# A head's choice in three pieces, and another order of ScalarE's and VectorE's work on tile 2's one-hots

**Profile.** How to read it: one execution, slowest core, us unless ns; L and a number is a source line. 1 busy time by engine, 2 the same in 40 slices (tenths; PEclk the granted TensorE clock), 3 DMA queues, 4 the chain that set the end, 5 groups by cost and what they waited for, 6 DMA issues and landing times.

```text
span 2780.2 us, 24763 instructions
## 1 busy us (share of the span) xinstructions
PE 2247.7 (81%) x8716; PEld 1576.3 (57%) x8716; DVE 1614.7 (58%) x3608; ACT 630.5 (23%) x1698; POOL 958.3 (34%) x772
## 2 busy tenths in 40 slices
PE   7999989989888987987787888778333589999990
PEld 6877768647667765666466536647322444444440
DVE  0023212113448567897665666866988777766667
ACT  2233122122112213231211103011687520000000
POOL 0000000000014333443554564633577235565555
PEclk9979999989999958998888998888555699999995
DMA  5523334434258866775889898966679369999997
GB/s 157 156 76 99 114 118 154 156 130 136 94 201 303 260 204 223 269 274 211 310 315 337 298 399 305 355 227 219 198 261 343 105 223 349 335 410 409 409 408 281
DMA packets 317168, 683.53 MB, mean 246 GB/s; under 512 B 21234, under 2 KB 175090, under 8 KB 316788
## 3 DMA queue, kind: packets, MB, share of 16 engines
q0 software_dynamic: 110592, 402.70, 39.5%
q1 hardware_dynamic: 200384, 266.54, 28.3%
q10 hardware_dynamic: 6068, 12.71, 1.3%
HBM read 679.78 MB, written 2.10 MB: 245 GB/s over the span
## 4 chain that ended last, share of the span: by engine, by line
PE 47%; DVE 21%; DMA 13%; POOL 8%; issue 6%; ACT 5%; ACTq 0%; another core or an unknown queue 0%; DVEq 0%; POOLq 0%
PE bank L608 46%; POOL SLOT L2213 8%; DVE SLOT L1672 7%; DMA SLOT<-in_peer_u,EI 7%; DMA SLOT<-in_peer_v,EI 5%; DVE ACC L1686 1%; ACT SPREAD L2137 1%; DVE X L1686 1%; DVE PB L1244 1%; PE bank L633 1%; DVE OH L1577 1%; DVE OH L1581 1%; DVE EX L1584 1%; ACT XS L1752 1%; PE bank L756 1%
## 5 line engine op out<-in xcount | busy, mean ns | idle before, releaser
L2213 POOL DMA_INDIRECT SLOT<-in_peer_u,EI x512 | 654.8, 1279 | 1521.6 <-DVE T L1536 880.5
L608 PE MATMUL bank<-HT,W 128*128 128x256 f32 x4032 | 949.7, 398 | 77.2 <-issue 51.3
L608 PEld LDWEIGHTS bank<-HT,W 128*128 128x128 f32 x4032 | 799.2, 200 | 207.9 <-issue 65.9
L1672 DVE CUSTOM_DVE_ANT_0 SLOT<-SLOT,H 128x1024 f32<-128x1024 f32 x384 | 454.8, 1222 | 47.9 <-DMA SLOT<-in_peer_u,EI 45.1
L2213 POOL DMA_INDIRECT SLOT<-in_peer_v,EI x256 | 303.3, 1185 | 278.0 <-DVE ACC L1686 138.9
L608 PE MATMUL bank<-H,SPREAD 128*128 128x512 f32 x680 | 305.9, 598 | 8.6 <-DMA H<-in_peer_v 8.1
L608 PEld LDWEIGHTS bank<-H,SPREAD 128*128 128x128 f32 x680 | 125.0, 190 | 182.8 <-issue 132.3
L1686 DVE SCALAR_TENSOR_TENSOR X<-SLOT,AA,X 128x1024 f32<-128x1024 f32 x128 | 164.5, 1285 | 70.0 <-DMA SLOT<-in_peer_v,EI 66.3
L1672 DVE CUSTOM_DVE_ANT_0 SLOT<-SLOT,ACC 128x1024 f32<-128x1024 f32 x128 | 153.8, 1223 | 76.3 <-DMA SLOT<-in_peer_u,EI 76.2
L1686 DVE SCALAR_TENSOR_TENSOR ACC<-SLOT,AA,ACC 128x1024 f32<-128x1024 f32 x128 | 164.1, 1282 | 10.0 <-DMA SLOT<-in_peer_v,EI 0.9
L608 PE MATMUL bank<-JK,SPREAD 128*128 128x512 f32 x344 | 156.1, 596 | 2.1 <-DMA JK<-in_peer_v 2.1
(11 more groups left out here) (297 smaller groups left out, 2421.1 us busy)
## 6 DMA issues: line engine op xcount, KB each, us to landing
W<-in_w_in SPq DMA_DIRECT2D x68, 1024.0 KB
W<-in_w_up SPq DMA_DIRECT2D x44, 1024.0 KB
H<-in_peer_v SPq DMA_DIRECT2D x85, 512.0 KB
JK<-in_peer_v SPq DMA_DIRECT2D x43, 512.0 KB
W<-in_w_down SPq DMA_DIRECT2D x20, 1024.0 KB
W<-in_peer_wq SPq DMA_DIRECT2D x16, 1024.0 KB
W<-in_w_o SPq DMA_DIRECT2D x8, 1024.0 KB
W<-in_w_out SPq DMA_DIRECT2D x8, 1024.0 KB
```

The lines of the kernel that those rows point to most:

```text
L608: return e.matmul(out, lhsT, rhs, start=start, stop=stop)
L1672: e.tensor_tensor_reduce(out=x, in0=x, in1=NORMED[t], scale=1.0, scalar=0.0, op0=ALU.mult, op1=ALU.add, accum_out=AA[t % 2][:, k:k + 1]).t ...
L2213: e.indirect_dma_start(out=SLOT_OF[s], out_offset=None, in_=a["peer_v_2"] if i >= P else a["peer_u_2"], in_offset=bass.IndirectOffsetOnAxi ...
```

**Starting point.**

| | us |
|---|---|
| three runs | 2789.11, 2776.78, 2775.79 |
| median | 2776.78 |
| profiled execution | 2782.02 |
| its span in the trace | 2780.2 |

**Computes.**

```
q = (xt @ wq).reshape(t, 8, 2, 128)
scores = einsum('thpd,hpnd->thpn', q, keys)              # 8 heads, 2 halves, 128 keys each
s_top, i_top = top_k(scores, 16)                         # 16 best of each half
cand = s_top[:, :, 0, :, None] + s_top[:, :, 1, None, :] # 256 pairs
c_score, c_idx = top_k(cand, 16)                         # 16 best pairs
expert = i1 * 128 + i2                                   # i1, i2: keys of the chosen pairs
gates = softmax(c_score)
a = gelu(einsum('td,thkd->thk', x, u_tab[expert]))       # 128 experts for each token
y = einsum('thk,thkd->td', gates * a, v_tab[expert])
```

**Patch.** Three things change. The head step becomes three steps, `best`, `pairs` and `numbers`, with a cost of 3.0 each instead of 9.0, and the list sets jobs between them: two, two and three for the first tile of a half; five for tile 1's; in half 1, tile 3's first head has its pieces behind jobs 54, 58 and 62, and the other seven behind each fourth job. Tile 2's groups have a job behind each fourth instead of each third. For tile 2 ScalarE makes the right side of each fourth group instead of each second, and DVE the others. ScalarE's copy of a group stands behind the making of the next group's sides for tile 1, and behind that of the second next for tile 2; it writes runs of four adjacent elements and reads PSUM with a jump of 128 elements, where before it read in order and wrote with the jump.

```diff
-HEAD = 9.0
+HEAD = ("best", "pairs", "numbers")
...
-    head = [[("head", t, h, HEAD) for h in range(8)] + [("picked", t, 0, 0.3), ("gates", t, 0, 0.7)] for t in (t0, t0 + 1)]
+    head = [[(part, t, h, 3.0) for h in range(8) for part in HEAD] + [("picked", t, 0, 0.3), ("gates", t, 0, 0.7)]
+            for t in (t0, t0 + 1)]
...
     for h in range(8):
-        steps.append(head[0].pop(0))
-        if h:
-            steps += [jobs[0].pop(0) for _ in range(6 if h == 1 else 7)]
+        for n in (2, 2, 2 if h == 1 else 3):
+            steps.append(head[0].pop(0))
+            if h:
+                steps += [jobs[0].pop(0) for _ in range(n)]
...
-            if later and n % 14 == 0:
+            if later and n % 5 == 0:
...
-            if n == 60:
+            if n in (54, 58, 62):
                 steps.append(later.pop(0))
         for n, step in enumerate(spreads[1]):
             steps.append(step)
-            if n % 3 == 1:
+            if n % 4 == 1:
                 steps.append(jobs[1].pop(0))
         for n, job in enumerate(jobs[1]):
             steps.append(job)
-            if later and n % 10 == 0:
+            if later and (n < 3 or n > 5 and n % 4 == 2):
...
+        def scalar_right(t, q):
+            return q % (2 if t == DENSE[0] else 4) == 0
...
-            def head(g, t, h):
+            def best(g, t, h):
...
                 top_sixteen(("top", t, h), [(T16[:, half, :], I16[:, half, :], SCORED[t][:, h, half, :])
                                             for half in range(2)])
+            def pairs(t, h):
                 w.wait_ge(*d_exp["top", t, h, "i2"])
...
                 top_sixteen(("best", t, h), [(CSC[:, h, :], CIX[:, h, :], PAIR)])
+            def numbers(g, t, h):
                 w.wait_ge(*d_exp["best", t, h, "i2"])
...
-                if q % 2:
+                if not scalar_right(t, q):
                     k = e.tensor_tensor(right, IOTA.unsqueeze(1).to_broadcast([P, 4, P]),
...
-                sides = [(right, 2)] * (q % 2 == 0) + [(left, 1)] * (t == DENSE[0])
+                sides = [(right, 2)] * scalar_right(t, q) + [(left, 1)] * (t == DENSE[0])
...
                     k.then_inc(*a_wts.mark("far", t, q))
-                if q:
-                    keep(t, q - 1)
-                if sides:
                     w.wait_ge(*a_wts["far", t, q])
...
                     k.then_inc(*a_wts.mark("ones", t, q))
+                behind = 1 if t == DENSE[0] else 2
+                if q >= behind:
+                    keep(t, q - behind)
                 if q == P // 4 - 1:
-                    keep(t, q)
+                    for q1 in range(q - behind + 1, q + 1):
+                        keep(t, q1)
...
-                    k = e.copy(part[:, :, 4 * q:4 * q + 4].rearrange("p n t -> p t n"),
-                               ps("spread", t, q)[:, :].rearrange("p (t n) -> p t n", t=4)[:, :, n0:n1])
+                    k = e.copy(part[:, :, 4 * q:4 * q + 4],
+                               ps("spread", t, q)[:, :].rearrange("p (t n) -> p n t", t=4)[:, n0:n1, :])
```

More of the change, by code:

```diff
@@ L1036, in spread @@
                         pb, _ = take(("spread", t, q), (a_wts, ("spread", t, q)))
-                        if t == DENSE[1] or q % 2:
+                        if t == DENSE[1] or not scalar_right(t, q):
                             w.wait_ge(*d_wts["ones", t, q])
-                        if t == DENSE[0] or q % 2 == 0:
+                        if t == DENSE[0] or scalar_right(t, q):
                             w.wait_ge(*a_wts["ones", t, q])
@@ L1526, in queries @@
                 for step in EXPERTS[g][:LEAD[g]]:
-                    if step[0] == "head":
+                    if step[0] == HEAD[0]:
                         catch_up("top", g, step[2])
@@ L1598, in spread @@
                 weighted = t == DENSE[1]
-                if q % 2 == 0 and not weighted:
+                if scalar_right(t, q) and not weighted:
                     return
@@ L1628, in expert @@
                     job(g, t, i)
-                elif kind == "head":
-                    head(g, t, i)
+                elif kind == "best":
+                    best(g, t, i)
+                elif kind == "pairs":
+                    pairs(t, i)
+                elif kind == "numbers":
+                    numbers(g, t, i)
                 elif kind == "spread":
```

**After the run.** The kernel now needs 2.9% less time.

The changed kernel takes 2696.3 us (median of four runs, 2692.6 to 2697.9) against 2776.6 in the same session: ratio 0.9708, 95% interval 0.9690 to 0.9726, so 80 us faster where 51 were forecast, and 6 us under the lower end of the stated range (2702). The sign was right. The term forecast at 3 became the largest, the spread's was too small as well, and that behind the rows was too large. The profiled execution took 2695.1 (span 2693.3), 86.9 less in span than the one of before, which lay 5.2 over its median.

What follows compares the result with a forecast made beforehand. It saw row transfers nearly full, then no engine full in tile 2's spread, then PE's rows with DMA near full. Gains 20 + 2 + 26 + 3 = 51 from 2782.0 gave 2731, less 5.2 to the median: 2726; 8-in-10 range 2702 to 2757.

Steps and rivals of the forecast that it cites:

- The steps beside the dense work: First 256 tokens' heads in pieces beside dense work: 3 us gained, bounds 5 lost to 20 gained.
- rival (c): Dense part gains more: PE's 46 idle us between 1015 and 1240 halve, 20 gained instead of 3: 2709; chance 0.11.
- Tile 2's spread: Tile 2's one-hots: stage falls from 78.9 to 59 us, PE at half clock; 20 gained, bounds 10 to 22.
- the ring: Tile 2's spread: DVE waits for PE, PE for ScalarE, ScalarE's copy for PE; 2.47 us a group, gone after.
- The three jobs that fall out cost nothing: Tile 2's spread does 8 jobs instead of 11; claimed free since POOL has nothing to do then.
- The rows and the jobs beside them: PE's rows stay 462 us; tile 3's jobs beside them go from 2.61 to 2.05 us, 26 us gained.
- rival (a): Beside PE's rows, pieces fill the six buffers badly: 2.31 us a job, 14 gained instead of 26: 2738; chance 0.17.
- The lead and tile 3's first head: Second half before tile 2's spread: split loses 4.4 at first rows, gains 6.4 at tile 3's first head; net 2.
- The copies: ScalarE's copies in the new form: 1.06 us taken, bounds 0.63 to about 2.1; counted as zero gain.
- (b): ScalarE's copy: its PSUM read jumps and costs 2.1 us, the spread's 20 are gone: 2749; chance 0.09.
- (d): Dense part: DVE reaches jobs before their rows land, PE stands behind DVE; slower, 2800; chance 0.05.
- (e): Transfers already set the end; savings in spread and between pieces return as row waits, only 2 + 3 remain: 2772; chance 0.05.

Runs made afterwards that it cites:

- dense_only: The kernel before with only the first 256 tokens' heads cut into three pieces: 2743.4 us, ratio 0.9865.
- quarter_between: The changed kernel with ScalarE's copies one group behind and between the making of a side and its Relu, for both tiles: 2697.0 us.
- spread_only: The kernel before with only tile 2's one-hots shared anew, the new copies, and one job to four groups: 2760.7 us, ratio 0.9933.
- tile3_only: The kernel before with only the second 256 tokens' heads cut into three pieces: 2758.6 us, ratio 0.9915.
- lead_whole: The changed kernel with the second half's second head, ahead of its first six jobs, whole again: 2698.9 us, ratio 0.9696.
- right_half: The changed kernel with ScalarE making every second right side of tile 2 again, copies still two groups behind: 2692.3 us.

**Why the prediction was right or wrong, point by point.**

- **The steps beside the dense work: the step that failed.** The mechanism was named ("each waits for the other: a shorter lump drains PE's banks less"), and its price was wrong. It said 3 us, "since DVE's own work stays", without a working, and left 20 as a bound and as rival (c) at 0.11; (c)'s 2709 came nearest. dense_only shows 37 (33 to 42), and the stretch of the profiles 33. VectorE's work did stay; what went was the time in which TensorE stood behind one lump, 3 to 4 us for each of eight. I did not follow a single head in the timeline: the eight of before, with TensorE out of work after 4.0 us in the mean, give 40 us for lumps of 9 and 9 for pieces of 3 (the estimate above). The bound of "DVE's idle 32" was also read from a window that ends at 1240, before the last two heads; to 1311 VectorE's idle time is 49.
- **Tile 2's spread**: the ring was read rightly, and so was VectorE's floor (56.5 worked out, 55.0 measured). The step taken, "PE at 1.2 GHz throughout", failed: 0.87 was granted, most of TensorE's groups took 1.06 to 1.16 us, and groups at the full clock stood already in the trace of before (2175.94). So the floor itself, taken for the best case with a gain of 22, was the time; 26.6 were gained from 81.6 where I had counted 78.9. The reason given for the ring's end is also half right: the copies two groups behind still wait, and with the share of a quarter the stage takes 55.6 even with the short copy one behind and between (quarter_between).
- **"The three jobs that fall out cost nothing"** is wrong. Alone, tile 3's pieces gave 27.3 us behind the rows (67.0 to 39.7), about the 26 forecast; with the new spread 46.0 us remain, five jobs more. spread_only shows the price by itself: 3.4 us more behind the rows, two jobs. Why it is five jobs with the pieces was not tested.
- **The rows and the jobs beside them** are right: 458.5 us of rows, begun 64 us earlier (22 were expected); 2.00 us a job (2.05), and rival (a)'s 2.31 did not come. Left behind the rows are 21 jobs, not 17.
- **The lead and tile 3's first head**, 4.4 lost and 6.4 gained, are not borne out: tile3_only's stretch takes 272.5 us against 270.7, and lead_whole gains nothing. VectorE does wait for the first row (2.43 and 0.93 us, less than the 5 expected), but the loss does not reach the end. The stretch's 4.8 us in the changed kernel come from neither part alone (spread_only's takes 269.1) and were not taken apart.

```profile
1882.22 1.23 DVE L1689 CUSTOM_DVE_ANT_0 SLOT<-SLOT,H 128x1024 f32<-128x1024 f32 x1 [2.43 <-DMA SLOT<-in_peer_u,EI]
...
1884.39 1.23 DVE L1689 CUSTOM_DVE_ANT_0 SLOT<-SLOT,H 128x1024 f32<-128x1024 f32 x1 [0.93 <-DMA SLOT<-in_peer_u,EI]
```
- **The copies** count zero, as said: 2694.2 with the old form. Rivals (b), (d) and (e) are refuted: the copy takes 0.59 us, VectorE shows no wait for rows between 1015 and 1280, and all three parts gain.

**What to carry to other kernels.**

Where one engine works in order for two masters, price its lumps singly: follow one in the timeline, see how long the other engines have work in hand (here 1.7 to 7.7 us, 4.0 in the mean), and count the rest as lost, lump by lump, since one lump is not all of them; cut it below that length, with the other work let in between. A ring of engines can be broken at more than one link, and the link to choose is the one that loads the engine that is late next least: here the copies' distance, not ScalarE's share. A job that is moved off a stage that gets shorter still has to be done, and it is paid for where it lands.

**What was not expected of the hardware.**

ScalarE reads PSUM with a jump of 512 bytes per element at nearly the speed of a straight read (128x512 in 0.58 to 0.59 us against 0.56) while the same jump on its write to SBUF costs 1.05 to 1.06. TensorE's granted clock differed for the same 256 rows of the spread: 0.69 over the 81.6 us of before, 0.87 after, 0.97 in right_half; the forecast had carried the 0.50 of the stretch ahead into the stage. Within the stage it stood now at one level and now at the other (0.50 and 1.00). What decides it there was not tested.
